# LRU gates by block with stacked rest rows, full-tile attention and an LRU output summed tile by tile, in a decoder block on eight cores

**Trace summary.** One profiled execution on the slowest core, in us unless ns is written; L12 is line 12 of the kernel. 1 busy time (PEld: TensorE's weight loads), 2 busy tenths in 40 slices (PEclk: granted clock), 3 DMA queues, 4 the chain that ended last, 5 costly groups with the idle time before them and its releaser, 6 DMA issues.

```text
span 639.2 us, 9000 instructions; the slowest of 8 cores (624.0 to 639.2 us)
## 1 busy us (share of the span) xinstructions
PE 610.8 (96%) x3617; PEld 521.9 (82%) x3617; DVE 377.4 (59%) x611; ACT 282.3 (44%) x388; POOL 9.7 (2%) x21
## 2 busy tenths in 40 slices
PE   2989999999999999999999999998999999999994
PEld 2857667887788878888888888896899999999993
DVE  2876555248434604776777766694762167766774
ACT  3755644254201212573562814627550354454443
POOL 2100000000000000000000000000000000000000
PEclk9987999999999969999999999997999999999999
DMA  6720003322336313422321332186499999999800
GB/s 172 290 77 1 34 8 137 119 98 98 130 114 220 122 61 114 133 87 95 135 85 33 145 116 99 49 231 246 137 328 152 330 341 331 324 332 370 355 1 33
DMA packets 28314, 100.40 MB, mean 157 GB/s; under 512 B 3169, under 2 KB 3297, under 8 KB 28274
## 3 DMA queue, kind: packets, MB, share of 16 engines
q1 hardware_dynamic: 27954, 98.77, 44.7%
q0 software_dynamic: 320, 1.06, 2.4%
HBM read 99.30 MB, written 0.52 MB: 156 GB/s over the span
## 4 chain that ended last, share of the span: by engine, by line
PE 82%; DVE 7%; DMA 5%; ACT 3%; issue 1%; SPq 1%; DVEq 0%; ACTq 0%
PE ps L1191 28%; PE ps L1157 17%; PE ps L1158 16%; PE ps L1159 16%; DMA x_T<-xT 3%; DMA w_raw<-wts 2%; DVE conv L920 1%; DVE lc L1070 1%; DVE x_sq L840 1%; PE ps L1403 1%; SPq L499 1%; PE ps L1405 1%; DVE la L1065 1%; DVE la L1069 1%; ACT w_hi L569 0%
## 5 line engine op out<-in xcount | busy, mean ns | idle before, releaser
L805 DVE TENSOR_TENSOR w_lo<-w_raw,w_hi 128x1024 fp32r<-128x1024 f32 (+1 forms) x58 | 66.5, 1150 | 58.3 <-ACT w_hi L569 58.2
L1191 PEld LDWEIGHTS ps<-h,w_raw 128*128 128x128 f32 x768 | 89.2, 190 | 1.8
L1191 PE MATMUL ps<-h,w_raw 128*128 128x130 f32 x768 | 89.5, 274 | 0.0
L569 ACT ACTIVATE w_hi<-w_raw 128x1024 fp32r<-128x1024 f32 (+1 forms) x58 | 57.4, 991 | 68.0 <-PE ps L1159 47.9
L1191 PEld LDWEIGHTS ps<-hw,w_raw 128*128 128x128 f32 x688 | 80.2, 190 | 4.2 <-DVE qk L1011 1.2
L1191 PE MATMUL ps<-hw,w_raw 128*128 128x130 f32 x688 | 81.9, 275 | 1.2 <-DVE qk L1011 1.0
L1157 PE MATMUL ps<-h,w_hi 128*128 128x512 f32 x176 | 72.0, 409 | 0.0
L1158 PE MATMUL ps<-h,w_hi 128*128 128x512 f32 x176 | 70.9, 403 | 0.0
L1159 PE MATMUL ps<-h,w_lo 128*128 128x512 f32 x176 | 70.5, 400 | 0.0
L1157 PE MATMUL ps<-w_hi,h 128*128 128x512 f32 (+2 forms) x88 | 37.7, 429 | 11.5 <-DVE w_lo L805 11.5
L1157 PE MATMUL ps<-xc_hi,w_hi 128*128 128x512 f32 x108 | 44.7, 414 | 3.3 <-DVE xc_lo L930 3.1
(11 more groups left out here) (246 smaller groups left out, 1023.2 us busy)
## 6 DMA issues: line engine op xcount, KB each, us to landing
w_raw<-wts SPq DMA_DIRECT2D x168, 512.0 KB, 12.7
x_T<-xT SPq DMA_DIRECT2D x8, 513.0 KB, 15.6
w_raw<-xrow SPq DMA_DIRECT2D x7, 512.0 KB, 4.1
w_raw<-wts SPq DMA_DIRECT2D x8, 256.0 KB, 3.2
xw<-xT POOLq DMA_DIRECT2D x1, 520.0 KB, 16.8
gain_row<-final_norm POOLq DMA_DIRECT2D x1, 512.0 KB, 21.1
out<-y_sq SPq DMA_DIRECT2D x2, 256.0 KB, 2.1
prm<-params SPq DMA_DIRECT2D x1, 149.0 KB, 2.6
```

Source lines behind the costliest of these rows:

```text
L569: fn(hi, raw(v), ACT.Copy).then_inc(w_rounded, 1)
L805: tt(lo, raw(v), f32(hi), ALU.subtract).then_inc(w_split_done, 1)
L1191: return mm(ps[:, bank, 0:W], raw(u)[:, at:at + P], x_part, start=start, stop=stop)
```

**Old kernel.**

| what | value |
|---|---|
| median of 3 runs | 638.85 us (638.8 to 639.32) |
| profiled execution, span of the slowest core | 639.2 us (0.35 above the median) |
| spans of the 8 cores | 624.0 to 639.2 us |
| TensorE busy | 96% of the span, 3617 matmul records |
| VectorE, ScalarE, POOL busy | 59%, 44%, 2% |
| moved by DMA | 100.40 MB, mean 157 GB/s |

**Reference program.**

```python
h = rms_norm(x, attn_norm)
q, k, v, g, f_low, x_lru, lru_gate, gate_a, gate_b = split(h @ w_in)
# A: gated linear attention, 4 heads, key 128, value 256, in chunks
gk = log_sigmoid(f_low @ gla_wf2 + gla_bf2) / 16      # f_low has 16 channels
o = gla_chunked(q, k, v, gk)                          # decay from the cumulated gk
y_a = (rms_norm(o, onorm) * silu(g)) @ gla_wo
# B: RG-LRU of width 1344 in 8 blocks of 168 channels
xc = causal_dwconv(x_lru, conv_w, conv_b)             # 4 taps
r = sigmoid(blockdiag(lru_wa) xc + ba);  i = sigmoid(blockdiag(lru_wx) xc + bx)
a = exp(-8 * r * softplus(a_param))
h_t = a_t * h_(t-1) + sqrt(1 - a_t^2) * (i_t * xc_t)  # a scan over all tokens
y_b = (h * gelu(lru_gate)) @ lru_wo
x = x + (sigmoid(gate_a) * y_a + sigmoid(gate_b) * y_b) @ w_out
u = causal_dwconv(rms_norm(x) @ ffn_wup)              # 2 x 3072 channels, 3 taps
x = x + (gelu(u_gate) * u_val) @ ffn_wdown
out = rms_norm(x, final_norm)
```

**Modification.**

- **Gates by block.** The three gates steps of the rest tiles are gone. The step of block b makes, beside the r and i of its 128 channels, a third product of 80 columns: r and i of its own 40 rest rows (`mixed`). The 40 rest rows of the input are no second tile: POOL copies them three times (hi, hi, lo) into `stack` (120 rows), whose weights are (lo or hi) of the same rows, so one matmul replaces three. A step is 3 outputs x 2 halves x (3 + 1) matmuls. POOL copies `mixed` to the rest tiles `rest_r` and `rest_i`. SP loads a gates unit in eight pieces.
- **Values.** The keys of the window were two blocks of 66 and 64 tokens; they are now one of 128 and one of the 2 halo tokens, whose hi and lo parts lie in 4 rows (`h_st`, two matmuls instead of three).
- **Forget gates.** `f_st` and `wf_st` stack hi, hi and lo in 81 rows: one matmul instead of three. `later_st` does the same with two.
- **Attention.** Scores of 128x128 and the halo's, full 128-row tiles for the values. q and k are projected early, before X0, and scaled with the decays in one piece.
- **LRU output.** Per tile (`YA`, 6 column tiles, 6 matmuls; nine of the eleven inside the plan) as soon as that tile's recurrence is done; the other two column tiles stay at the end.
- New orders, new slots for `xc`, 12 slots from the end of YA10.

```diff
-PE_ORDER = """xp6 Q0 KW0 Q1 KW1 KW2 Q2 Q3 xp7 KW3 G3 at G4 ...
+PE_ORDER = """xp6 G3 at xp8 ot LG0 xp7 G5 ssq G6 G4 G7 LG1 ...
...
+def taken_at(u):
+
+    if u in SPLIT_NTH and WORK[u][0] != "DN" and u > MAIN_U:
+        return SPLITS[SPLIT_NTH[u] - 2] + 0.5
+    if u == U["X", 0]:
+        return u - 0.5
+    return u
...
-LOADS = [U[s] for s in LOAD_ORDER if s in U] + [U["K", 2], U["K", 3], U["X", 0]]
-LOADS += [u for u in range(NU) if u not in LOADS]
+LOADS = [U[s] for s in LOAD_ORDER if s in U] + [U["K", 2], U["K", 3]]
+LOADS += sorted((u for u in range(NU) if u not in LOADS), key=lambda u: (taken_at(u), u))
...
+                if name == "gates":
...
+                    sp.dma_start(part(0, slice(0, P), P), to_main[:, :, 0, :]).then_inc(loaded, 16)
+                    sp.dma_start(part(GW, slice(0, P), BREST),
+                                 rest[:, :, at * P + row:at * P + row + BREST]).then_inc(loaded, 16)
+                    for copy in range(3):
+                        rows = slice(copy * BREST, (copy + 1) * BREST)
+                        sp.dma_start(part(GX, rows, P), to_main[row:row + BREST, :, 1, :]).then_inc(loaded, 16)
+                        sp.dma_start(part(GX + GW, rows, BREST),
+                                     rest[row:row + BREST, :, 3 * P + row:3 * P + row + BREST]).then_inc(loaded, 16)
...
+            def load_stack(n):
+
+                b = BLOCK_ORDER[n]
+                row, (hi, lo) = ROW_OF[b], xc(REST_OF[b])
+                pool.wait_ge(xc_split, XP_NTH[REST_OF[b]] + 1)
+                if n >= 2:
+
+                    pool.wait_ge(unit_done, U["gates", BLOCK_ORDER[n - 2]] + 1)
+                for at, src in enumerate((hi, hi, lo)):
+                    pool.dma_start(f32(stack[n % 2][at * BREST:(at + 1) * BREST, :]),
+                                   f32(src[row:row + BREST, :])).then_inc(stacked[n % 2], 16)
+
+            def move_mixed(n):
+
+                b = BLOCK_ORDER[n]
+                row, rest = ROW_OF[b], REST_ORDER.index(REST_OF[b])
+                pool.wait_ge(gate_free, 3 * n + 3)
+                if rest:
+
+                    pool.wait_ge(recurred, TILE_NTH[REST_ORDER[rest - 1]] + 1)
+                for at, dst in enumerate((rest_r, rest_i)):
+                    pool.dma_start(dst[row:row + BREST, :], mixed[at * BREST:(at + 1) * BREST, :]).then_inc(moved, 16)
...
+                elif name == "gx":
                     act.wait_ge(unit_done, U["gates", n] + 1)
-                    fn(lc[g % 2][:, :], banks(4), ACT.Tanh, scale=0.5,
-                       bias=half_b[:, LT + n:LT + n + 1]).then_inc(i_free, 1)
+                    if BLOCK_NTH[n]:
+
+                        act.wait_ge(moved, 32 * BLOCK_NTH[n])
+                    fn(mixed[:, :], banks(gate_bank(n, 2), 2 * BREST), ACT.Tanh, scale=0.5,
+                       bias=mixed_b[0:2 * BREST, n:n + 1]).then_inc(gate_free, 1)
...
-                product(ps[:, 0, :], f_hi[:, toks], f_lo[:, toks], wf_hi[:, :], wf_lo[:, :], True, True).then_inc(z_done, 1)
+                mm(ps[:, 0, :], f_st[:, toks], wf_st[:, :], start=True, stop=True).then_inc(z_done, 1)
...
-                for blk, (t0, n) in enumerate(KEYS):
-                    for half in range(2):
-                        d = 4 + 2 * blk + half
-                        if k == 0:
-                            pe.wait_ge(kx_split, d + 1)
-                        last = product(ps[0:n, d, :], *hx(k, W0 + t0, n), *weights(U[step], half * HALF, HALF),
-                                       k == 0, k == KD - 1)
+                for half in range(2):
+                    if k == 0:
+                        pe.wait_ge(kx_split, 4 + half + 1)
+                    product(ps[:, 4 + half, :], *hx(k, W0 + HALO, P), *weights(U[step], half * HALF, HALF),
+                            k == 0, k == KD - 1)
+                pe.wait_ge(h_copied, 1)
+                for half in range(2):
+                    if k == 0:
+                        pe.wait_ge(kx_split, 6 + half + 1)
+                    w_hi, w_lo = weights(U[step], half * HALF, HALF)
+                    halo = h_st[:, k, :]
+                    mm(ps[0:HK, 6 + half, :], halo, w_hi, start=k == 0, stop=False)
+                    last = mm(ps[0:HK, 6 + half, :], halo, w_lo, start=False, stop=k == KD - 1)
...
-            def gate(bank, unit, tiles):
-
+            def gate(unit, b, k):
+
+                nth, size = BLOCK_NTH[b], (P, P, 2 * BREST)[k]
+                if 3 * nth + k >= 2:
+
+                    pe.wait_ge(gate_free, 3 * nth + k - 1)
+                (w_hi, w_lo), (hi, lo) = weights(unit, k * P, size), xc(b)
+                st = weights(unit, GX + k * P, size)[1]
                 for half in range(2):
                     toks = slice(half * HALF, (half + 1) * HALF)
-                    for n, (at, t) in enumerate(tiles):
-                        hi, lo = xc(t)
-                        last = product(ps[:, bank + half, :], *weights(unit, at * P), hi[:, toks], lo[:, toks], n == 0,
-                                       n == len(tiles) - 1)
+                    dst = ps[0:size, gate_bank(b, k) + half, :]
+                    product(dst, w_hi, w_lo, hi[:, toks], lo[:, toks], True, False)
+                    last = mm(dst, st[0:3 * BREST, :], stack[nth % 2][:, toks], start=False, stop=True)
                 return last
+
+            def part_of_y(t):
+
+                begin(("YA", t))
...
+                pe.wait_ge(recurred, t + 1)
+                for c in range(YA_COLS):
+                    last = mm(y_out(c), raw(U["YA", t])[:, c * P:(c + 1) * P], hl[:, t, :], start=t == 0 and c % 3 == 0,
+                              stop=t == LT - 1 and c % 3 == 2)
+                last.then_inc(unit_done, 1)
```

More of the change, by code:

```diff
@@ L77 @@
 N_A = A_AP + LT
[L83 to L90, removed]
@@ L141 @@
 XP_LAST = XP_ORDER[-1]
[L142 to L146, removed]
-HL_PARTS = (slice(0, LT - 1), slice(LT - 1, LT))
+BLOCK_ORDER = [n for s, n in PLAN if s == "gates"]
+BLOCK_NTH = {b: n for n, b in enumerate(BLOCK_ORDER)}
+LAST_BLOCK = {t: max((b for b, _ in blocks), key=lambda b: BLOCK_NTH[b]) for t, blocks in RESTS.items()}
@@ L152 @@
+ROW_OF = {b: row for blocks in RESTS.values() for b, row in blocks}
+GATE_ORDER = [n for s, n in DVE_PLAN if s == "gated"]
+TILE_NTH = {t: n for n, t in enumerate(GATE_ORDER)}
+REST_ORDER = [t for t in GATE_ORDER if t >= LBLOCKS]
+assert [t for t in GATE_ORDER if t < LBLOCKS] == BLOCK_ORDER
+XC_SLOT = {10: 0, 6: 1, 8: 2, 7: 3, 2: 1, 1: 3, 0: 0, 5: 1, 9: 3, 3: 0, 4: 2}
+XC_AFTER = {2: 6, 1: 7, 0: 10, 5: 2, 9: 1, 3: 0, 4: 8}
 SPLIT_NAMES = ("xp", "K", "X", "V", "gates", "DN")
 SPLITS = [U["K", 0], U["K", 1], U["xp", 10], U["K", 2], U["K", 3]]
-SPLITS += [u for u in range(NU) if UNITS[u][0] in SPLIT_NAMES and u not in SPLITS]
+SPLITS += [u for u in range(NU) if WORK[u][0] in SPLIT_NAMES and u not in SPLITS]
@@ L169, in raw_ring @@
+LOAD_PARTS = {"gates": 8, "YA": YA_COLS}
 def raw_ring():
-    last, uses, units = [None] * RAW, [0] * RAW, [None] * NU
+    last, count, units = [None] * RAW, [0] * RAW, [None] * NU
     for nth, u in enumerate(LOADS):
@@ L200, in width @@
 def width(u):
-    name, n = UNITS[u]
-    return 512 if name == "gates" and n < LBLOCKS else 1024
+    return 2 * GX if WORK[u][0] == "gates" else 1024
 RING_A = EARLY_A + [s for s in PLAN if s[0] in OWN_STEPS]
 A_NTH = {s: n for n, s in enumerate(RING_A)}
-RING_B = [("yb", c) for c in range(KD)] + [("OUT", c) for c in range(KD)]
+RING_B = [("OUT", c) for c in range(KD)]
 RING_B += [(s, j) for j in range(FT) for s in ("UPG", "UPV")]
@@ L533, in _ @@
+            order.after(nc.gpsimd.memset(halo_ok[:, :], 1.0))
+            for base in (1, 3):
+                order.after(nc.gpsimd.affine_select(out=halo_ok[:, :], in_=halo_ok[:, :], compare_op=ALU.not_equal, fill=0.0,
+                                                    base=-base, pattern=[[256, W]], channel_multiplier=1))
+            nc.gpsimd.memset(f32(later_st[:, :]), 0.0).then_inc(setup, 1)
             pool.dma_start(begun[:, :], pad[0, P - 1:S:P].partition_broadcast(P),
@@ L546, in _ @@
+            load_stack(0)
+            load_stack(1)
+            nc.gpsimd.memset(rest_r[:, :], 0.0)
+            order.after(nc.gpsimd.memset(rest_i[:, :], 0.0))
+            for n in range(LBLOCKS):
+                move_mixed(n)
+                if n + 2 < LBLOCKS:
+                    load_stack(n + 2)
+            pool.wait_ge(unit_done, U["xp", XP_LAST] + 1)
             pool.dma_start(xw[:, :, :], xT[:, :, W0:TW].rearrange("k p t -> p k t")).then_inc(xw_loaded, 16)
@@ L1248, in sum_columns @@
                 pe.wait_ge(ms_ready["x"], 1)
-                for n, (t0, m) in enumerate([(i * P, P) for i in range(PRE)] + [(W0 + t0, m) for t0, m in KEYS]):
-                    last = mm(ps[0:m, 1, n:n + 1], x_sum[:, t0:t0 + m], ones[:, 0:1], start=True, stop=True)
+                pe.wait_ge(xs_copied, 1)
```

(3 more changed lines are left out.)

427 lines of the change are left out of this document (254 added, 173 removed).

**Outcome.** The edit saved 4.0% of the run time.

The changed kernel is faster: 0.9595 of the time before (95% interval 0.9549 to 0.964), about 613 us against 638.8, its runs between 608.5 and 615.6 (runs that the chip disturbed are left out throughout). The profiled execution took 608.5 us, with a span of 606.8 on its slowest core, core 6; it was the shortest of the four. The forecast was 598 with a range of 584 to 624: right in sign, 15 us too low in size.

The account below looks back on a forecast made before the run. TensorE was taken as the bound, busy 610.8 of 639.2 us. Terms -42.5 - 5.0 - 6.4 - 1.6 + 8.2 + 6.5 = -40.8 gave 598.4, forecast as 598 us, range 584 to 624.

Parts of the forecast that it names:

- Matmul terms: TensorE's gates, values, forget gates and attention output: fewer or closer matmuls, 42.5 us less in sum.
- the other bound: Gates steps: 48 stacked 120-row matmuls would cost 0.2 us more each, 9.6 us; the forecast took 0.
- Clock at the attention: Attention output: with full tiles the granted clock no longer falls, 5.0 us less, between 0 and 5.0.
- X0: First own x row tile, loaded last: 3.1 us of TensorE wait, plus 3.3 us of low clock.
- Early slots: Query and key projections ahead of X0 with only three raw slots: about 1.0 us lost over eight.
- Rest rows: Stack copies ahead of gates steps: 3.5 us wait at the last block, 3 at other meetings, 6.5 more.
- The LRU output moved: no price: Same 88 matmuls, 54 moved into the plan; the last recurrence hidden with 4 us to spare, no price.
- VectorE at 90%: From xp1 to the end of gates5, VectorE needs 87 us against TensorE's 97: it fits.
- VectorE sets the pace: Rival, chance 0.10: from xp1 on VectorE's queue plus waits on ScalarE exceeds TensorE's 97 us by 10: 608 us.
- its own test: Wrong if matmul distances fall by much less than 42 us, or waits above 15 us stand in the middle.
- The slower rival: Chance 0.04: stack copies late at every block, 3 us a step using up the 40.8 gain; priced at 645.
- The late-copies rival: Chance 0.14: rest-row copies land after 16.8 us, late at the first, fourth and last stacks: 623 us.

Follow-up runs that it names:

- Run 7: Attention matmuls on 64 and 66 key rows instead of 128, in the changed kernel with X0 early, the edits of runs 1 and 3 and a shorter wait: ratio 0.9439.
- run 8: Kernel before the change, with input projection xp8 moved between the attention's scores and its output: ratio 1.0151, 10 us more.
- run 3: Changed kernel with the weights of each gates unit and each YA unit as one load instead of eight and six: ratio 0.953, 4.2 us less.
- run 11: Four small orders changed in the changed kernel with X0 early, the edits of runs 1 and 3 and a shorter wait: ratio 0.9261, some 593 us.
- run 10: Weight loads from block 3's gates on held until block 5's stack landed, in the kernel run 7 started from: ratio 0.952, 9 us more than that kernel.
- run 5: Kernel before the change, with 120 matmuls of 512 columns left out of its three rest-row gates steps: ratio 0.9977, 1.5 us less.
- run 6: Changed kernel with 15 more 512-column matmuls in each of eight gates steps, 120 in all: ratio 0.9972, 24.1 us more than the changed kernel.
- run 1: Changed kernel with GpSimd issuing the last block's three stack copies ahead of block 5's copies out of mixed: ratio 0.9536, 3.8 us less.

**Why the prediction was right, and where it was not.**

- **Matmul terms: right.** A stacked matmul follows in 0.23 us (268.08 to 268.31), the 128-row price, so the 9.6 us of the other bound did not come. A forget-gate matmul costs 0.23 to 0.29, an attention group 0.67.
- **Clock at the attention: right in size, not in reason.** 1.00 on all cores in 215 to 240 after the earlier trace rows. Run 7 takes half-filled rows away as the whole reason, and run 8 the long row of narrow matmuls; that the 5.0 us came is luck as far as is known.
- **X0: the wait right, its clock half as dear.** 3.22 us against 3.1. The low clock behind it cost 1.7 us (0.83 in 110 to 120), not 3.3.
- **Early slots: mis-sized.** 1.0 us was forecast for the eight projections. On that core 3.0 came (0.55 and 2.44), and 1.7 more by the low clock behind the second (0.83 in 100 to 110, ahead of X0). That the two clock terms make 3.4, close to the 3.3 forecast for X0 alone, is luck.
- **Rest rows: the place right, the size short.** Forecast 3.5 at the last stack and 3 elsewhere. Measured 4.80 and 2.45 on that core, 5.8 in the mean at the last one, and the low clock behind it, 3.4 us, which I had priced at X0 and forgot here. GpSimd's issue costs 0.51 us, not the 0.93 of the earlier trace rows; the landing, 8.3 to 9.9 us on that core, was between my 3.7 and 10.7.
- **Not in the sum: 2.0 at f_st, 1.4 for leaving gate banks, and 3.6 at the tail.** "The LRU output moved: no price" looked at hl alone. Its units' weights come 64 KB at a time, and when seven slots open at once they come late (run 3).
- **VectorE at 90%: it fits.** TensorE waits for tiles that leave (m_a) no more than 1.4 us, on three cores; with the copies' waits gone that grows to 2.8 (run 11). The rival "VectorE sets the pace" names 608, close to what was measured, but its sign, TensorE waiting for xc_lo, did not come on any core.
- **By its own test the prediction missed on the waits.** It called itself wrong if waits above 15 us stood in the middle. Without the first 90 us and the one wait at the end, TensorE waited 17.2 us in the mean of the cores, and over 15 on seven of eight. Most of it came at places that the prediction names; the gate banks and the tail it does not name.
- **The slower rival's sum is wrong.** With 3.3 us of low clock behind each of eight waits (26.4), 14.4 us of waiting use up the 40.8, 1.8 us a step and not 3; and 8 x 5.6 on 598.4 is 643, not 645. That rival was nearer than it was priced.

The overlooked pieces on that core are 2.0 (early slots) + 0.8 (stacks) + 3.4 (low clock behind the last stack) + 2.0 (f_st) + 1.4 (gate banks) + 3.6 (tail) = 13.2 us, which would make 611.6; the span was 606.8. The X1 wait of 0.8 was absent there. And the sum starts from core 0 of the kernel before, which had waited at 39 us and run at the low clock behind that (6 x 0.28 = 1.7 us), which core 6 of the changed kernel did not:

```profile
39.38 1.60 PE L1234 MATMUL ps<-x_sq,ones 128*128 128x512 f32 x2 [1.96 <-DVE x_sq L840]
...
38.00:44.00 6.00, 4.62 (x11) 3.19 (x12) 4.47 (x6) 3.52 (x9) 0.00 (x0) 0.72 0.25 90
```

Together these are 4.5 us, which leaves 607.1; smaller terms on both sides are left out. The executions that are not profiled are longer still, 611 to 616. In part the slowest of eight cores collects chance: over the traces the wait for the squares of x at the start varies from 0 to 4.9 us between cores, and in the changed kernel's the waits of the tail from 0 to 3.6. But the mean core was longer there as well (603.3 to 606.4 against 601.5), which no trace explains.

The late-copies rival was right in mechanism (weights in the same engines), wrong in size: up to 12 us in the changed kernel instead of 16.8, and at two steps of eight, of which it had named the last. The Trainium skill's rule named there (SBUF — State Buffer, "Who interferes with whom"), that GpSimd's descriptors are blocked beside a VectorE instruction in a two-port mode, was not put to the test by run 10: that page of the Trainium skill names copy, cast and tensor_scalar for these modes, and VectorE's trace while the copies were issued has TENSOR_TENSOR, SCALAR_TENSOR_TENSOR and a scan. So "wherever VectorE is full" was more than the rule says, and it did not show.

**What to carry to other kernels.**

A matmul's distance is its price only while the order of the other engines has room; take the matmuls out of the old kernel alone before you book them (run 5), and put them back into the new one (run 6). A wait that is removed may only uncover the next one, so look for what took its place before you call an edit worthless (runs 1, 3 and 11). Small copies that share the DMA engines with a weight stream should be issued before the slots of the stream open, not behind an instruction that waits (run 1).

**What the runs showed of the hardware.**

While GpSimd multiplies x by the norm, a VectorE instruction that meets it takes 2.96 us instead of 1.28 (the changed kernel, core 6; both engines' timelines):

```profile
24.72 2.53 POOL L651 TENSOR_TENSOR hw<-x_T,prm 128x1040 f32<-128x1040 f32 x1 [15.20 <-DMA x_T<-xT]
...
25.37 2.96 DVE L1000 SCALAR_TENSOR_TENSOR h<-x_T,prm,h 128x1026 fp32r<-128x1026 f32 x1
...
29.39 1.28 DVE L1000 SCALAR_TENSOR_TENSOR h<-x_T,prm,h 128x1026 fp32r<-128x1026 f32 x1
```

The Trainium skill (SBUF — State Buffer, "Who interferes with whom") says that a VectorE instruction with two SBUF inputs contends with a GpSimd instruction that reads SBUF; by that rule, the trace agrees.

The same 160 KB copy lands in a median of 5.5 us or of 12.1, by what the weight stream does beside it. The Trainium skill (DMA: Bandwidth & Descriptors, "Queues, rings and completion order") says that each DMA engine takes turns between its queues a packet at a time; that fits copies from another queue that slow down beside the stream without standing behind all of it. The runs show the slowing, not the turns.
